# Two of three early column blocks of w_ple moved from in front of the gate to between w_o and w_up

**Profiler page.** How to read it: one execution, slowest core, us unless ns; L and a number is a source line. 1 busy time by engine, 2 the same in 40 slices (tenths; PEclk the granted TensorE clock), 3 DMA queues, 4 the chain that set the end, 5 groups by cost and what they waited for, 6 DMA issues and landing times. The chain is left out here.

```text
span 764.9 us, 7574 instructions; the slowest of 8 cores (759.4 to 764.9 us)
## 1 busy us (share of the span) xinstructions
PE 689.4 (90%) x2826; PEld 418.9 (55%) x2826; DVE 632.8 (83%) x668; ACT 566.7 (74%) x651; POOL 18.8 (2%) x27
## 2 busy tenths in 40 slices
PE   1999999999999998999999999898889798978975
PEld 1666654534545554555656565555455455554655
DVE  2778889699879979978788888977787888887886
ACT  2867999765796868877767677866776776766884
POOL 0000000000000000500000000000000000000011
PEclk9999999999999999888888888999999999999986
DMA  9999999999999999999999999999999999999981
GB/s 285 335 344 347 338 344 338 342 344 343 338 342 348 345 344 339 341 344 337 340 342 344 342 333 349 337 332 348 338 341 335 344 344 345 342 341 341 337 291 31
DMA packets 19476, 253.13 MB, mean 331 GB/s; under 512 B 2248, under 2 KB 2248, under 8 KB 3184
## 3 DMA queue, kind: packets, MB, share of 16 engines
q1 hardware_dynamic: 18960, 251.67, 96.2%
q10 hardware_dynamic: 304, 0.60, 0.3%
q0 software_dynamic: 176, 0.38, 0.2%
HBM read 252.12 MB, written 0.52 MB: 330 GB/s over the span
## 5 line engine op out<-in xcount | busy, mean ns | idle before, releaser
L1123 DVE TENSOR_TENSOR low<-raw,hi 128x2048 fp32r<-128x2048 f32 (+1 forms) x230 | 514.5, 2264 | 98.5 <-ACT hi L808 96.9
L808 ACT ACTIVATE hi<-raw 128x2048 fp32r<-128x2048 f32 (+1 forms) x230 | 425.9, 1885 | 80.0 <-DMA raw<-w_up 30.1
L477 PE MATMUL ps<-hi,x_hi 128*66 128x512 f32 x348 | 144.9, 416 | 0.8 <-ACT hi L808 0.8
L479 PE MATMUL ps<-hi,x_lo 128*66 128x512 f32 x348 | 144.1, 414 | 0.0
L477 PE MATMUL ps<-low,x_hi 128*66 128x512 f32 x348 | 100.8, 414 | 3.8 <-DVE low L1123 3.7
L477 PE MATMUL ps<-hi,xg_hi 128*66 128x512 f32 (+1 forms) x224 | 90.2, 403 | 4.7 <-ACT hi L808 4.6
L479 PE MATMUL ps<-hi,xg_lo 128*66 128x512 f32 (+1 forms) x224 | 89.1, 398 | 0.0
L647 PE MATMUL ps<-low,f_st 128*128 128x512 f32 x176 | 54.2, 432 | 26.2 <-DVE low L1123 25.9
L477 PEld LDWEIGHTS ps<-low,x_hi 128*66 128x66 f32 x348 | 49.9, 146 | 42.1 <-DVE low L1123 8.8
L477 PEld LDWEIGHTS ps<-hi,x_hi 128*66 128x66 f32 x348 | 50.8, 146 | 36.2 <-ACT hi L808 2.8
L479 PEld LDWEIGHTS ps<-hi,x_lo 128*66 128x66 f32 x348 | 50.9, 146 | 33.6 <-issue 0.7
(11 more groups left out here) (167 smaller groups left out, 527.3 us busy)
## 6 DMA issues: line engine op xcount, KB each, us to landing
raw<-w_up SPq DMA_DIRECT2D x44, 2048.0 KB, 18.4
raw<-w_in SPq DMA_DIRECT2D x28, 2048.0 KB, 21.7
raw<-w_down SPq DMA_DIRECT2D x22, 2048.0 KB, 20.6
raw<-w_o SPq DMA_DIRECT2D x8, 2048.0 KB, 17.9
raw<-w_ple_gate SPq DMA_DIRECT2D x14, 1024.0 KB, 20.3
raw<-w_b_out SPq DMA_DIRECT2D x4, 2048.0 KB, 18.9
raw<-w_a_out SPq DMA_DIRECT2D x4, 2048.0 KB, 18.1
raw<-w_ple_gate SPq DMA_DIRECT2D x1, 2048.0 KB, 20.6
```

Source lines behind the costliest of these rows:

```text
L477: mm = pe.matmul(o, x_hi[:, first + k, 0:rows], cols, start=is_hi and first + k == 0, stop=not is_hi and first + k == chunks - 1)
L479: pe.matmul(o, x_lo[:, first + k, 0:rows], cols, start=False, stop=False)
L808: f(hi[:, q % HI_SLOTS, a:b], raw[:, u % RAW_SLOTS, h * HALF + a:h * HALF + b], ACT.Copy).then_inc(hi_ready, 1)
L1123: dve.tensor_tensor(low[:, u % RAW_SLOTS, part], raw[:, u % RAW_SLOTS, part], as_f32(hi[:, q % HI_SLOTS, a:b]), ALU.subtract).then_inc(lo_ ...
```

**Old kernel.**

| | us |
|---|---|
| median of 3 runs | 764.52 (764.18 to 764.97) |
| the profiled execution, its own time | 766.76 |
| its span on the slowest core (core 3) | 764.9 |
| spans of the other cores | 759.4 to 763.0 |
| HBM read per core | 252.12 MB, 330 GB/s over the span |

**Reference program.**

```python
x = x + rmsnorm(merged @ w_o, mix_post_g)                  # second residual, called x2
h2 = rmsnorm(x, ffn_pre_g)
up = causal_depthwise_conv(h2 @ w_up, conv_f_w, conv_f_b)
f = (gelu(u_gate) * u_val) @ w_down
x = x + rmsnorm(f, ffn_post_g)                             # third residual, called x3
e = (p @ w_ple) * sigmoid(x @ w_ple_gate)
x = x + rmsnorm(e, ple_post_g)
```

**Modification.** A new unit U_PLE_FIRST follows w_o in UNITS. It loads the first two column blocks (128 x 2048 floats, 1 MB); U_PLE now loads only the third (128 x 1024, 0.5 MB, before it 128 x 3072). All later units move by one slot of raw. PE multiplies the two blocks right after the last half of w_o, into a PSUM bank that the first y block has left. ACT copies the bank into a new SBUF tile pe_pair, between the halves of the second w_up unit, and gated_e(0) reads that tile. GpSimd fills pt_pair before the copies of x2 and not after them. In front of the gate PE keeps two matmuls, one on each side of row_sum.

```diff
+U_PLE_FIRST = len(UNITS)
+UNITS += [("w_ple", 0)]
...
@@ SP @@
-                part = slice(0, PLE_LATE if u == U_PLE else UNIT)
+                part = {U_PLE_FIRST: slice(0, 2 * PLE_BLOCK), U_PLE: slice(2 * PLE_BLOCK, PLE_LATE)}.get(u, slice(0, UNIT))
...
@@ PE, after the loop over w_o @@
+            u = U_PLE_FIRST
+            pe.wait_ge(p_in, 16)
+            pe.wait_ge(pt_paired, 3)
+            pe.wait_ge(raw_in[u % RAW_SLOTS], 16 * (u // RAW_SLOTS + 1))
+            pe.wait_ge(yg_ready, 1)
+            for n in range(2):
+                for k in range(PLE // P):
+                    at = n * PLE_BLOCK + k * W
+                    mm = pe.matmul(ps[:, bank_of(B_O)], pt_pair[:, n, k], raw[:, u % RAW_SLOTS, at:at + W], start=n + k == 0, stop=n + k == 2)
+                mm.then_inc(halves_used, 1)
...
@@ PE, after w_down @@
-            for n in range(2):
-                for k in range(PLE // P):
-                    mm = ple_product(n, k)
-            mm.then_inc(halves_used, 1)
-            ple_product(2, 0)
+            ple_product(0).then_inc(halves_used, 1)
             pe.wait_ge(halves_filled, 4)
             pe.wait_ge(fs_ready, NG)
             pe.wait_ge(squared, 2 * NG + PAIRS)
             row_sum(3, [(slice(0, P), (R_F, pair)) for pair in range(PAIRS)]).then_inc(row_summed, 1)
-            ple_product(2, 1).then_inc(halves_used, 1)
+            ple_product(1).then_inc(halves_used, 1)
...
@@ ACT, after x2_hi @@
             split(U_UP[0][0] + 1, 0)
+            act.wait_ge(halves_used, used(U_PLE_FIRST))
+            f(pe_pair[:], ps[:, bank_of(B_O)], ACT.Copy).then_inc(pe_kept, 1)
             split(U_UP[0][0] + 1, 1)
...
@@ DVE, gated_e(0) @@
-                dve.tensor_tensor(at_place(e_rows, E_PARTS[i]), at_place(sg, E_PARTS[i]), pe_out(i), ALU.mult).then_inc(e_ready, 1)
+                dve.tensor_tensor(at_place(e_rows, E_PARTS[i]), at_place(sg, E_PARTS[i]), pe_out(i) if i > 0 else pe_pair[:], ALU.mult).then_inc(e_ready, 1)
```

More of the change, by code:

```diff
@@ L288, in build @@
         pt_pair = own("pt_pair", [P, 2, PLE // P, P])
+        pe_pair = own("pe_pair", [P, W])
         cursor[0] = max(cursor[0], r_dead)
@@ L354, in build @@
         gelu_ready, f_hi_ready, bottom_ready = (sem(n) for n in ("gelu_ready", "f_hi_ready", "bottom_ready"))
-        pe_made, gate_bottom, sigmoid_ready, table_loaded, product_ready = (sem(n) for n in ("pe_made", "gate_bottom", "sigmoid_ready", "table_loaded", "product_ready"))
+        pe_made, pe_kept, gate_bottom, sigmoid_ready, table_loaded, product_ready = (sem(n) for n in ("pe_made", "pe_kept", "gate_bottom", "sigmoid_ready", "table_loaded", "product_ready"))
         gains_hi_ready, to_rows_ready, gain_ready = (sem(n) for n in ("gains_hi_ready", "to_rows_ready", "gain_ready"))
@@ L420, in _ @@
                 pool.dma_start(gains_in[at:at + N_GAINS], gains).then_inc(gain_in, 16)
+            pool.wait_ge(halves_used, used(U_OUT_A + NG - 1))
+            nc.gpsimd.memset(pt_pair[:], 0.0).then_inc(pt_paired, 1)
+            pool.wait_ge(pt_paired, 1)
+            pool.wait_ge(p_in, 16)
+            for side, half in enumerate((LOWER, UPPER)):
+                nc.gpsimd.tensor_copy(pt_pair[:, side, :, half], pt[:]).then_inc(pt_paired, 1)
+                pool.wait_ge(pt_paired, side + 2)
             pool.wait_ge(turned, T_X2 + NG)
@@ L436, in _ @@
                     pool.wait_ge(halves_filled, 2 * i + j + 1)
[L438 to L442, removed]
             pool.wait_ge(f_lo_ready, FB)
@@ L669, in between @@
                                 pe.wait_ge(yg_ready, NG)
+                                pe.wait_ge(pe_kept, 1)
                                 spread_gain(1, 0, P)
@@ L689, in _, with ple_product @@
             u = U_PLE
-            pe.wait_ge(p_in, 16)
             pe.wait_ge(raw_in[u % RAW_SLOTS], 16 * (u // RAW_SLOTS + 1))
[L692 to L699, removed]
+            def ple_product(k):
+                at = 2 * PLE_BLOCK + k * W
+                return pe.matmul(pe_out(1), pt[:, k], raw[:, u % RAW_SLOTS, at:at + W], start=k == 0, stop=k == 1)
             def row_sum(bank, terms, last=True):
@@ L973, in y_squares @@
                 square_sum(ps[0:NEAR, bank_of(B_O + n)], R_Y, n)
-            for u in range(U_O + 1, U_UP[0][0]):
+            for u in range(U_O + 1, U_PLE_FIRST):
                 for h in range(2):
@@ L1401, in gated_e @@
                 dve.wait_ge(sigmoid_ready, i + 1)
-                if i < 2:
+                if i == 0:
+                    dve.wait_ge(pe_kept, 1)
+                elif i == 1:
                     dve.wait_ge(halves_used, used(U_PLE))
```

**After the run.** Run time stayed within half a per cent, up by 0.25%.

| | before | after |
|---|---|---|
| median of 12 runs each, us | 764.85 | 766.97 |
| the profiled execution, its own time | 766.76 | 767.14 |
| its span on the slowest core | 764.9 (core 3) | 765.3 (core 4) |

The ratio of the times is 1.0025, with a 95% interval from 1.0014 to 1.0036: the kernel became slower, by 1.9 us where 0.9 was forecast.

A forecast was written before the change was run, and what follows sets the result against it. Bound: a never-pausing weight stream (252 MB at some 340 GB/s) plus a tail of about 25 us. Terms 0, -0.05, +3.1, -2.75 and +0.6 sum to +0.9: 764.52 becomes 765.4 us, range 763.4 to 767.4.

The forecast's parts named there:

- Second residual, 0: Between w_o and w_up: x2 comes 3.1 us later, the moved matmuls fit PE's wait, the stream never pauses; cost 0.
- The cover: At the second residual: PE's wait hides the four moved matmuls, done by 297.7, before the transposes at about 299.6.
- that case: At the second residual: were PE's wait no longer hiding the moved matmuls, PE would be 1.2 us later than before.
- w_down late by 3.1: At the gate's entrance: the last w_down unit lands 3.1 us later, so the gate stage starts late; +3.1 us.
- row_sum, -0.05: Before the gate: removing the matmuls gains only 0.05 to 0.1 us, since row_sum also waits for ACT's squares.
- rival 2: Gate entrance: the removed matmuls did hold the gate, so the kernel gets 3.4 us faster, 761.1; 4 in 100.
- Taken up by DVE's gaps, -2.75: Gate stage: DVE's waits for data, 3.16 us in sum, absorb most of the late start; -2.75 us.
- Rival 1: Gate stage: lateness is not made up and runs into the tail, 767.6, up to 769.3; 20 in 100.
- Clock, +0.6: Gate entrance: more PE idle drops the granted clock to 0.50 on most cores, slowing the first product; +0.6 us.
- the late copy: Gate stage: after the slow first product, ACT's copy of the second gate block comes 0.85 us late.
- The line of transfers: Gate's entrance: queued transfers outlast the 3 us later release, still 12.5 us deep, so the stream ends unchanged.
- Rival 3: Tail: a better clock there makes the kernel faster, 763.5; over 1.5 us faster has 6 in 100.

The follow-up runs named there:

- e11: The changed kernel itself, unaltered, run a third time, on chip 4: 0.9986 (0.9972 to 1.0000) of the kernel before.
- e1: The changed kernel with four plain matmuls, result unread, put back in front of row_sum: 1.0013 of the kernel before.
- e9: The changed kernel with ACT's sigmoid table load moved into the gate loop and four plain, unread matmuls in front of row_sum: 0.9982 of the kernel before.
- e2: The changed kernel with only 0.25 MB of w_ple loaded early, the rest late (product wrong): 0.9998 of the kernel before.
- e3: The changed kernel with only 0.5 MB of w_ple loaded early, the rest late (product wrong): 0.9998 of the kernel before.

**Why the prediction came out too low.**

- **Second residual, 0: right where the clock is high.** No wait at the four matmuls, x2 later by the transfer, no pause of the stream. The cover was thinner than forecast, 0.45 us on core 3 and 1.62 on core 4 against 1.9 (299.6 - 297.7), and in e11 it was gone: PE goes from them into the transposes without a gap. The forecast named that case but gave it no condition.
- **w_down late by 3.1: right** as far as one execution of each can tell, 3.02 on one chip and 3.43 in the first pair.
- **row_sum, -0.05: right.** 4.48 us after w_down in both kernels. The four matmuls stood beside work of ACT and DVE; rival 2 fell with that.
- **Taken up by DVE's gaps, -2.75: this term was mis-sized.** Measured on one chip: 1.36, and 2.15 in the first pair. The working read the gaps of core 3 and took them for the kernel's. Core 3 had the largest of all eight (3.16, against a mean of 2.54 and as little as 1.34). What a stage can give back is its length less that of the stage without waits: mean 42.36 - 40.21 = 2.15 in the first pair; in the second 41.70 - 40.34 = 1.36 were given back. Core 0 had 41.10 - 40.20 = 0.9 us. On core 3 itself the term was close (43.05 - 40.21 = 2.84); what failed was to take it for all. Which core ends last differs from run to run, so the mean over cores was the number to take. It also fits the doses, though on two chips: 0.5 MB costs nothing on one, 1 MB costs 1.9 us on the other. Rival 1, the lateness that is not made up, had its point of decision at 1.5 us left over; 3.02 - 1.36 leaves 1.66. So by its own condition it was rival 1 that came, which had 20 in 100, and the median of 766.97 lies past the forecast's own neighbourhood (up to 766.0) while still inside the stated range.
- **Clock, +0.6: the fall was right, its price and its place were not.** It fell on all eight cores, as it had on core 4 alone before, and with e1's matmuls in the idle stretch it did so on none in front of the gate; with that the trace agrees with what the Trainium skill (TensorE: Matmul & The Clock Gate, "Why this matters for your kernels") says of long idle gaps between bursts of matmuls. But on most cores the fall was over before or early in the gate's first product (3.67 us on cores 3, 4 and 5, 4.27 or 4.28 on cores 0, 1 and 7, where 5.37 was forecast). In front of it, it slowed line 712, the transposes or row_sum, beside ACT's table load, and 0.15 to 0.20 us of that showed. On cores 2 and 6 the product did take the forecast time, 5.43 and 5.61. Yet their stages are 40.20 us like the others, so nothing is seen of the late copy even where the product was slow.
- **The line of transfers: right.** 15.6 us were forecast for the link of 18.7; the medians went from 20.3 to 16.0.

The two wrong sizes lay on opposite sides: 0.4 too much for the clock, 1.4 too little for lateness. That they cancel in part is luck; without it the sum would have been further off. Rival 3, a faster tail, is not seen: 6.61 and 6.65 us.

The best of the kernels that compute the whole block, with the kernel before beside them, is e9: 0.9982 with an interval that reaches 1.0002, and a mean span 1.22 us shorter. It ran only on chip 4, where the change itself cost nothing twelve minutes later, so whether it beats the kernel before on the other chips is open.

**What to carry to other kernels.**

When transfers are moved ahead in a stream that is always full, everything up to the next place where data do not move becomes late by their time. What can be won back there is at most the stage's length less the work of its busiest engine, taken over all cores, and not the gaps of the core that the page shows. On a chip where the stream was not full in front of the moved bytes, the loss did not appear; so look at the stream there first. Idle time that is made in front of a stage is a price too, even where another engine's work hides it: it shows when that work is taken away.

**What the runs showed of the hardware.**

- The sign of a change of 0.2% depended on the chip or its condition at the time; these runs cannot tell which. The same kernel gave 1.0025 twice with mean granted clocks of 0.97 to 0.98, and 0.9986 at 0.91, where the stretches of cores 0, 3 and 4 between 40 and 400 us have 0.83 to 0.99. The intervals of each comparison do not reach from the one to the other.
- The stage's floor is exact: 40.20 to 40.23 us on all eight cores in the changed kernel's first trace, and on seven of eight in its second, while the same cores' spans differ by 7 and 5 us.
- PE idle for 3.48 us in front of row_sum went with a fall of the granted clock to 0.50 before the gate's first product on all eight cores, in both traces of the changed kernel; with PE busy there (e1, e9) it stayed at 1.00 from the end of w_down up to that product on all eight.
- Transfers of 0.25, 0.5 and 1 MB in a full queue brought no visible loss: on cores 1 and 4, e2 and e3 moved 337 to 343 GB/s in 270 to 310 and in 690 to 730 us, and the kernel before 337 to 342.
